# The modulation of a two-block transformer kernel: multiply and add of w_mod rows on GpSimd in place of two-column products on the PE

## The chip, the cores and the metric

The kernel runs on one core of a Trainium2 chip, in float32. The metric is the device time of one execution in microseconds (us). Before the change it is 4600.7 us, the median of 3 runs (4600.06 to 4607.57).

The engines are called as in the profile: PE (matrix products; PEld is its weight load), DVE (VectorE), ACT (ScalarE), POOL (GpSimd) and SP (SyncE, which here only issues DMAs).

## The reference

The model is two transformer blocks on 1024 tokens of width 1024. The first has dilated attention, a convolution mixer and a gated feed-forward. The second has a gated delta rule, a pooling mixer and a convolutional feed-forward, and it is steered by a modulation of its own:

```python
def modulation(cond, w_mod, b_mod):
    m = jax.nn.silu(cond) @ w_mod + b_mod
    return jnp.split(m[..., None, :], N_MOD, axis=-1)

sh1, sc1, gt1, sh2, sc2, gt2 = modulation(c, w_mod, b_mod)
csh1, csc1, cgt1, csh2, csc2, cgt2 = modulation(c_ctx, w_mod, b_mod)
hx = rms_norm_2(x, g_pre_mix) * (1 + sc1) + sh1
hc = rms_norm_2(ctx, g_pre_mix) * (1 + csc1) + csh1
```

`w_mod` is 1024 x 6144, 24 MB. Of the six parts of the second product (`c_ctx`) the model uses only the first two, `csh1` and `csc1`. The modulation depends on `c`, `c_ctx` and the weights alone, and the first place that needs it is the second block's normalisation.

## The kernel before

Everything is put into one list of steps by a planner (class `Plan`). Each engine then walks the list from its first step to its last and emits its part of each (`sync_program`, `pool_program`, `scalar_program`, `vector_program`, `tensor_program`). So each engine's queue has the order of the list, and an instruction that waits holds back all that stands behind it in its queue. Semaphore counts carry the dependences; `begin_phase` makes all engines drain, and GpSimd first waits there for all stores.

**Weights.** All weight blocks of the first block stand in one list (`first_plan`, L2485) and are fetched in that order by SyncE (`fetch`, L246; L1443 to L1446). A block is 512 KB (256 KB for `attn_out`) and lands in one of three raw buffers, taken in turn. The weights of the model's own products are split into two parts, `whi` on ACT (L1795) and `wlo` on DVE (L2008), into one of five pairs of buffers, and every product is three matrix instructions per term. A raw buffer is free again once its `wlo` is made. A modulation block is not split: it is read straight from its raw buffer, which is free only when the reader is done. SyncE waits for the raw buffer before it issues a fetch, so a fetch whose buffer is taken holds back all later fetches and loads on that queue. `prefetch` (L276) runs at most four blocks ahead of the step that takes one.

**Where the modulation stands.** `w_mod` is cut into 48 blocks. `modulate` (L463) takes one at the end of each of the 16 iterations of the first block's mix outputs (`first_mix_outputs`, two halves of 8), of the 22 iterations of the first half of its feed-forward and of the first 10 of the second half (`feed_forward`, L915). In both loops a turn of the raw buffers is one iteration: `conv_out`, `attn_out`, `mod` in the mix loop and gate, up, `mod` in the feed-forward. So `mod` blocks have one raw buffer for themselves there. Before, block j holds 128 columns of all 1024 rows:

```python
mods = [("mod", mod[:, :, j * P:(j + 1) * P], KD, P, False) for j in range(6 * KD)]
```

The step makes eight products of a 128x128 weight with the two columns of `context` (silu of `c` and of `c_ctx`), summed in one PSUM bank (L1630, the helper `product` at L1595), and DVE adds the bias (L2034). The raw buffer is free when PE is through.

**Around it.** A mix iteration is 24 products of `conv_out` and 12 of `attn_out`, each of 512 columns, and four DVE operations that merge them with gates loaded by SyncE (`gate_load`). After the 8 iterations of a half come the `mix_out` products (`project_rows`), beside which the other half's convolution is normalised, and the residual (`add_residual`): on POOL's queue each of its four tiles loads x (L1553), waits for DVE's last operation on the tile, and issues the store (L1555). In the list, the residual of a half stands between that half's last modulation block and the next half's first. A feed-forward iteration is 48 products of 512 columns, then, after each half, the down products and a residual of the same kind. POOL computes nothing in these stages: its queue holds loads and stores there.

Of the kernel before, what the change touches and what calls it, by code (L numbers as in the profile page):

```python
# [9 lines left out]
ALU = mybir.AluOpType  # L10
# [3 lines left out]
P = 128  # L14
S = 1024
D = 1024
KD = D // P
# [133 lines left out]
class Plan:  # L151
# [311 lines left out]
    def modulate(self):  # L463
        if self.taken == len(self.blocks) or self.blocks[self.taken][0] != "mod":
            return
        j = self.mods
        self.mods += 1
        block = self.weights_take("mod")
        b, st = self.project("mod", "mod", 2, [(block.hi[:, k, :], self.context[:, k, :]) for k in range(KD)],
                             [block.ready, self.context_ready], dve=1, dst=self.mod[:, j, :],  # L470
                             shift=self.v_b_mod[:, j:j + 1].to_broadcast([P, 2]))
        self.weights_done(block, st.full)
        self.release(b, st.dve_done)
        self.mod_ready = [st.dve_done]

    def modulated_gain(self, col, gain, index, n):
        st = self.add("mod_gain", "mod", dve=n, ready=self.mod_ready, gain=gain,
                      pairs=[(col[:, m, :], self.mod[:, index * KD:(index + 1) * KD, m]) for m in range(n)])
        return [st.dve_done]
# [240 lines left out]
    def first_mix_outputs(self, free):  # L720
# [9 lines left out]
        assert self.cursor == end  # L730
        self.add("row_load", src=broadcast(a["g_post_mix"], D), dst=gain[:, :], free=latest(free), sem="in_gain")
# [768 lines left out]
def pool_program(pool, plan, sems):  # L1500
    w = Once(pool, sems)
    for st in plan.steps:
# [65 lines left out]
        elif kind == "prep_lower":  # L1568
# [5 lines left out]
            pool.tensor_tensor(st.m["vb"][:, :, :], st.v3, st.vb_scale, ALU.mult).then_inc(done, 1)  # L1574
        elif kind == "prep_first":
# [13 lines left out]
def tensor_program(pe, plan, sems):  # L1589
# [19 lines left out]
    for st in plan.steps:  # L1609
# [14 lines left out]
        elif kind in ("glu_gate", "glu_up", "gate", "v", "qk", "conv_out_mm", "attn_out_mm", "ffn_gate", "ffn_up", "ffn_side",  # L1624
                      "z", "qkv", "pool", "pool_mix", "conv_mean", "mod"):
# [4 lines left out]
            product(st.y, st.terms).then_inc(sems[st.full[0]], 1)  # L1630
        elif kind == "toep":
# [367 lines left out]
def vector_program(dve, plan, sems):  # L1999
    w = Once(dve, sems)  # L2000
    for st in plan.steps:
# [30 lines left out]
        elif kind == "mod":  # L2032
            w.wait_ge(*st.full)
            dve.tensor_tensor(st.dst, st.y, st.shift, ALU.add).then_inc(sems["mod_dve"], 1)  # L2034
        elif kind == "mod_gain":
            for token in st.ready:
                w.wait_ge(*token)
            for col, scale in st.pairs:
                dve.scalar_tensor_tensor(col, scale, 1.0, st.gain, ALU.add, ALU.mult).then_inc(sems["mod_dve"], 1)
# [445 lines left out]
def first_plan(a):  # L2485
# [18 lines left out]
    mods = [("mod", mod[:, :, j * P:(j + 1) * P], KD, P, False) for j in range(6 * KD)]  # L2504
# [40 lines left out]
def schedule(nc, ctx, arg, scratch, out):  # L2545
# [10 lines left out]
    free = p.begin_phase(p.after_half)  # L2556
# [53 lines left out]
```

## Time and profile before

| | before |
|---|---|
| median of 3 runs | 4600.7 us |
| profiled execution, its own time | 4603.9 us |
| its span | 4602.1 us |
| PE busy, share of the span | 3937.7 us, 86% |
| DVE busy | 2042.7 us, 44% |
| ACT busy | 1237.8 us, 27% |
| POOL busy | 348.9 us, 8% |
| PE's share of the chain that ended last | 53% |
| mean granted clock of PE | 0.918 |
| first mix half, second mix half | about 1299 to 1385 us, 1464 to 1557 us |
| feed-forward iterations, first and second half | 1615 to 1910 us, from 2037 us on |

Busy time leaves out waits and the issuing of DMAs. Times in rows are us from the start of the span, durations in groups are ns. A matrix instruction's duration in the trace is longer than the distance to the next one, since they overlap; the distance is what counts for the time. The word after `<-` in brackets is what ended an idle time.

### The profile page before, as it was taken

To read this page: it belongs to the slowest core of one execution; us is meant where nothing else is said; L and a number is where in the kernel's file an instruction comes from. 1 tells how busy PE (TensorE), PEld (TensorE's weight loads), DVE (VectorE), ACT (ScalarE), POOL (GpSimd) and SP (SyncE) were. 2 spreads that over 40 slices of the span, in tenths; PEclk is the share of its full clock that TensorE was granted. 3 is DMA by queue.
4 is the path that set the end of the run, shared out by engine and by line. 5 is a ranking of instruction groups with operands and counts; after the bars stand their busy time and mean duration, and the time that the engine had idled before them with its cause. 6 is when DMAs were issued, how large, how long until landed. Compare 5 with 4: busy or idle time off the path is not lost.

```text
span 4602.1 us, 47616 instructions
## 1 busy us (share of the span) xinstructions
PE 3937.7 (86%) x19523; PEld 3249.1 (71%) x19523; DVE 2042.7 (44%) x3431; ACT 1237.8 (27%) x1911; POOL 348.9 (8%) x405
## 2 busy tenths in 40 slices
PE   2799998998677999999995997688888569999997
PEld 2577876876455778878874776577777458877875
DVE  3464424434564432333344553544444544444542
ACT  2033233233323222322223321212111222232321
POOL 1000000100000000000000000333332000000000
PEclk8898898898788999999997996799999789999998
DMA  3321121121253544434333221200000332233322
GB/s 91 54 64 43 56 61 41 54 61 47 80 155 120 169 133 124 143 109 129 109 106 110 82 67 64 71 19 19 10 19 24 97 124 79 82 110 120 100 92 73
DMA packets 419052, 381.01 MB, mean 83 GB/s; under 512 B 15846, under 2 KB 344155, under 8 KB 418836
## 3 DMA queue, kind: packets, MB, share of 16 engines
q1 hardware_dynamic: 395444, 301.06, 21.8%
q0 software_dynamic: 23392, 76.90, 5.7%
q8 instruction: 155, 2.54, 0.2%
q14 instruction: 61, 0.50, 0.0%
HBM read 323.18 MB, written 54.72 MB: 82 GB/s over the span
## 4 chain that ended last, share of the span: by engine, by line
PE 53%; DVE 9%; DMA 5%; ACT 3%; issue 2%; POOL 2%; POOLq 0%; SPq 0%; DVEq 0%; ACTq 0%
PE bank L1595 31%; PE bank L1677 12%; PE bank L1600 8%; DMA x<-scratch_x 2%; POOL C L1581 1%; DVE x L2176 1%; PE bank L1606 1%; DVE wlo L2008 1%; DMA x<-in_x_dram 1%; DVE T L2351 1%; ACT whi L1795 1%; DVE bank L2173 1%; DVE acc L2238 0%; DMA conv<-scratch_conv 0%; PE bank L1768 0%
## 5 line engine op out<-in xcount | busy, mean ns | idle before, releaser
L2008 DVE TENSOR_TENSOR wlo<-raw,whi 128x1024 fp32r<-128x1024 f32 (+1 forms) x421 | 504.3, 1202 | 1019.6 <-ACT whi L1795 1018.4
L1595 PE MATMUL bank<-half_hi,whi 128*128 128x512 f32 x1664 | 666.1, 400 | 35.9 <-DVE wlo L2008 17.0
L1595 PE MATMUL bank<-half_hi,wlo 128*128 128x512 f32 x1664 | 662.6, 398 | 0.0
L1595 PE MATMUL bank<-half_lo,whi 128*128 128x512 f32 x1664 | 661.4, 397 | 0.0
L1795 ACT ACTIVATE whi<-raw 128x1024 fp32r<-128x1024 f32 (+1 forms) x421 | 433.6, 1035 | 564.3 <-PE bank L1677 293.3
L1595 PE MATMUL bank<-h_hi,whi 128*128 128x512 f32 x1024 | 419.5, 410 | 6.0 <-DVE h_lo L2031 6.0
L1595 PE MATMUL bank<-h_hi,wlo 128*128 128x512 f32 x1024 | 411.0, 401 | 0.0
L1595 PE MATMUL bank<-h_lo,whi 128*128 128x512 f32 x1024 | 410.6, 401 | 0.0
L1595 PEld LDWEIGHTS bank<-half_hi,whi 128*128 128x128 f32 x1664 | 316.7, 190 | 110.4 <-issue 20.8
L1595 PEld LDWEIGHTS bank<-half_lo,whi 128*128 128x128 f32 x1664 | 316.8, 190 | 73.4
L1595 PEld LDWEIGHTS bank<-half_hi,wlo 128*128 128x128 f32 x1664 | 315.7, 190 | 72.0
L2068 DVE SCALAR_TENSOR_TENSOR conv<-u,vec,conv 128x1024 f32<-128x1024 f32 x240 | 307.9, 1283 | 6.4
L1677 PE MATMUL bank<-whi,a_hi 128*128 128x512 f32 x704 | 282.6, 401 | 12.5 <-issue 12.5
L1677 PE MATMUL bank<-wlo,a_hi 128*128 128x512 f32 x704 | 280.0, 398 | 0.0
L1677 PE MATMUL bank<-whi,a_lo 128*128 128x512 f32 x704 | 280.0, 398 | 0.0
L1595 PEld LDWEIGHTS bank<-h_hi,whi 128*128 128x128 f32 x1024 | 200.0, 195 | 53.8 <-issue 10.7
L1595 PEld LDWEIGHTS bank<-h_hi,wlo 128*128 128x128 f32 x1024 | 198.4, 194 | 45.0
L1595 PEld LDWEIGHTS bank<-h_lo,whi 128*128 128x128 f32 x1024 | 199.1, 194 | 42.5 <-issue 0.5
L1595 PE MATMUL bank<-v,turned 128*128 128x65 f32 x560 | 101.3, 332 | 81.3 <-ACT turned L1843 80.7
L1677 PEld LDWEIGHTS bank<-whi,a_hi 128*128 128x128 f32 x704 | 133.4, 190 | 44.5 <-issue 13.4
L1595 PEld LDWEIGHTS bank<-v,turned 128*128 128x128 f32 x560 | 92.3, 245 | 95.8 <-ACT turned L1843 95.4
L1677 PEld LDWEIGHTS bank<-wlo,a_hi 128*128 128x128 f32 x704 | 133.3, 189 | 32.4
(348 smaller groups left out, 5940.0 us busy)
## 6 DMA issues: line engine op xcount, KB each, us to landing
raw<-in_w_in_dram SPq DMA_DIRECT2D x92, 512.0 KB, 3.9
raw<-in_w_ffn_in_dram SPq DMA_DIRECT2D x88, 512.0 KB, 5.3
raw<-in_w_up_dram SPq DMA_DIRECT2D x88, 512.0 KB, 3.8
raw<-in_w_mod_dram SPq DMA_DIRECT2D x48, 512.0 KB, 3.9
raw<-in_w_ffn_out_dram SPq DMA_DIRECT2D x44, 512.0 KB, 3.8
raw<-in_w_down_dram SPq DMA_DIRECT2D x44, 512.0 KB, 3.4
scratch_x<-x POOLq DMA_DIRECT2D x24, 512.0 KB, 2.9
x<-scratch_x SPq DMA_DIRECT2D x24, 512.0 KB, 3.9
```

What stands on the lines that cost most here:

```text
L1581: pool.tensor_tensor(st.m["C"][:, :, :], st.m["L"][:, :, :], st.level, ALU.mult).then_inc(sems[f"{st.sem}_pool"], 1)
L1595: done = pe.matmul(out, lhsT, rhs, start=n == 0, stop=n == len(terms) - 1)
L1600: done = pe.matmul(bank[:, h * P:(h + 1) * P], lhsT, rhs, start=True, stop=True)
L1606: done = pe.transpose(bank[:width, n * P:n * P + rows], piece, ident[:rows, :rows])
L1677: done = pe.matmul(st.banks[t][:, :], a, b, start=st.first and n == 0, stop=st.last and n == len(terms) - 1)
L1795: act.activation(st.hi, st.raw, ACT.Copy).then_inc(sems["weight_act"], 1)
L2008: dve.tensor_tensor(st.lo, st.raw, st.hi.bitcast(F32), ALU.subtract).then_inc(sems["weight_dve"], 1)
L2068: dve.scalar_tensor_tensor(st.acc, src, weight, st.acc, ALU.mult, ALU.add).then_inc(done, 1)
L2173: dve.scalar_tensor_tensor(bank[:, :], bank[:, :], inv, st.gain[:, cols], ALU.mult, ALU.mult).then_inc(done, 1)
L2176: dve.tensor_tensor(st.x[:, cols], st.x[:, cols], bank[:, :], ALU.add).then_inc(done, 1)
L2351: dve.tensor_tensor(x, x, st.banks[n][:, :], ALU.subtract).then_inc(done, 1)
```

## The change

`w_mod` is fetched in blocks of two row groups (2 x 128 rows) by 512 columns, again 48 blocks of 512 KB, now 12 groups of columns with four blocks each. For each of the two row groups of a block, POOL multiplies the 128x512 weights with the column of `context` (one scalar for each partition) into `mod_tmp`, and adds that to an accumulator of 128x512 (the first time it copies). This is done for both conditions in the first four groups of columns, 16 blocks that are the 16 of the mix loop, and for `c` alone in the other eight. So a block is 8 POOL instructions in the mix loop and 4 in the feed-forward, 256 in all, each of which waits for the one before it. After the fourth block of a group, PE sums the accumulators over the partitions with one-column products (8 or 4, with the constant 1/1024), and DVE scales by 1024 and adds the bias: 64 products and 12 DVE operations in all. There is one accumulator for each condition, so the next group's first block waits for PE's sums. The raw buffer of a block is free when POOL is through with it. In the step list all stands where it stood. The accumulators lie behind the buffers of the first block's halves, and the feed-forward's tiles begin behind them.

```diff
--- before.py
+++ after.py
@@ -463,18 +463,31 @@
     def modulate(self):
         if self.taken == len(self.blocks) or self.blocks[self.taken][0] != "mod":
             return
-        j = self.mods
+        c, kp = divmod(self.mods, KD // 2)
         self.mods += 1
         block = self.weights_take("mod")
-        b, st = self.project("mod", "mod", 2, [(block.hi[:, k, :], self.context[:, k, :]) for k in range(KD)],
-                             [block.ready, self.context_ready], dve=1, dst=self.mod[:, j, :],
-                             shift=self.v_b_mod[:, j:j + 1].to_broadcast([P, 2]))
-        self.weights_done(block, st.full)
-        self.release(b, st.dve_done)
-        self.mod_ready = [st.dve_done]
+        pair = (0, 1) if c < 2 * KD // 4 else (0,)
+        acc = [self.acc[m][c % len(self.acc[m])] for m in pair]
+        st = self.add("mod", "mod", pool=4 * len(pair), ready=latest(block.ready, self.context_ready), first=kp == 0,
+                      acc=[x[:, :] for x in acc], before=None if kp == 0 else self.mod_last,
+                      free=latest(*[self.acc_free[x.name] for x in acc]) if kp == 0 else [],
+                      terms=[[(m, block.hi[:, k, :], self.context[:, 2 * kp + k, m:m + 1]) for m in pair] for k in range(2)], tmp=self.mod_tmp[:, :])
+        self.mod_last = st.pool_done
+        self.weights_done(block, self.mod_last)
+        if kp == KD // 2 - 1:
+            b, bank_free = self.take()
+            y = self.bank[b][:, 0:8].rearrange("p (j m) -> p j m", m=2)
+            st = self.add("mod_sum", "modsum", dve=1, bank_free=bank_free, full=self.full(b), acc_done=self.mod_last,
+                          sums=[(y[:, j, m:m + 1], acc[m][:, j * P:(j + 1) * P], self.mean[:, 0:1]) for j in range(4) for m in pair],
+                          mean_ready=self.mean_ready, dst=self.mod[:, 4 * c:4 * c + 4, 0:len(pair)], y=y[:, :, 0:len(pair)],
+                          shift=self.v_b_mod[:, 4 * c:4 * c + 4].unsqueeze(2).to_broadcast([P, 4, len(pair)]))
+            self.release(b, st.dve_done)
+            for x in acc:
+                self.acc_free[x.name] = [st.full]
+            self.mod_ready = [st.dve_done]
 
     def modulated_gain(self, col, gain, index, n):
-        st = self.add("mod_gain", "mod", dve=n, ready=self.mod_ready, gain=gain,
+        st = self.add("mod_gain", "modsum", dve=n, ready=self.mod_ready, gain=gain,
                       pairs=[(col[:, m, :], self.mod[:, index * KD:(index + 1) * KD, m]) for m in range(n)])
         return [st.dve_done]
 
@@ -728,6 +741,10 @@
         self.cursor = end - KD * (HALF + 2) * 4
         conv = self.place("conv", [P, KD, HALF + 2])
         assert self.cursor == end
+        self.acc = [[self.place(f"mod_acc{i}", [P, HALF])] for i in range(2)]
+        self.mod_tmp = self.place("mod_tmp", [P, HALF])
+        self.acc_free = {x.name: latest(free) for group in self.acc for x in group}
+        self.after_mod = self.cursor
         self.add("row_load", src=broadcast(a["g_post_mix"], D), dst=gain[:, :], free=latest(free), sem="in_gain")
         gain_ready = self.count("in_gain", 16)
         oT = [(self.place(f"oT{h}_hi", [P, 4, HALF], F32R), self.place(f"oT{h}_lo", [P, 4, HALF], F32R)) for h in range(2)]
@@ -1572,6 +1589,24 @@
                 w.wait_ge(*token)
             pool.tensor_tensor(st.m["kbe"][:, :, :], st.k3, st.kbe_scale, ALU.mult).then_inc(done, 1)
             pool.tensor_tensor(st.m["vb"][:, :, :], st.v3, st.vb_scale, ALU.mult).then_inc(done, 1)
+        elif kind == "mod":
+            done, n = sems["mod_pool"], st.pool
+            for token in latest(st.ready, st.free):
+                w.wait_ge(*token)
+            if st.before:
+                w.wait_ge(*st.before)
+            for k, terms in enumerate(st.terms):
+                for m, weight, column in terms:
+                    if st.first and k == 0:
+                        pool.tensor_scalar(st.tmp, weight, column, None, ALU.mult).then_inc(done, 1)
+                        w.wait_ge("mod_pool", n + 1)
+                        pool.tensor_copy(st.acc[m], st.tmp).then_inc(done, 1)
+                    else:
+                        pool.tensor_scalar(st.tmp, weight, column, None, ALU.mult).then_inc(done, 1)
+                        w.wait_ge("mod_pool", n + 1)
+                        pool.tensor_tensor(st.acc[m], st.acc[m], st.tmp, ALU.add).then_inc(done, 1)
+                    n += 2
+                    w.wait_ge("mod_pool", n)
         elif kind == "prep_first":
             w.wait_ge(*st.lower)
             pool.tensor_tensor(st.m["C"][:, :, :], st.m["L"][:, :, :], st.level, ALU.mult).then_inc(sems[f"{st.sem}_pool"], 1)
@@ -1622,12 +1657,19 @@
                 w.wait_ge(*token)
             turns(st.bank, st.pieces).then_inc(sems[st.full[0]], 1)
         elif kind in ("glu_gate", "glu_up", "gate", "v", "qk", "conv_out_mm", "attn_out_mm", "ffn_gate", "ffn_up", "ffn_side",
-                      "z", "qkv", "pool", "pool_mix", "conv_mean", "mod"):
+                      "z", "qkv", "pool", "pool_mix", "conv_mean"):
             for token in st.ready:
                 w.wait_ge(*token)
             for token in st.bank_free:
                 w.wait_ge(*token)
             product(st.y, st.terms).then_inc(sems[st.full[0]], 1)
+        elif kind == "mod_sum":
+            w.wait_ge(*st.acc_done)
+            for token in latest(st.bank_free, st.mean_ready):
+                w.wait_ge(*token)
+            for y, acc, column in st.sums:
+                done = product(y, [(acc, column)])
+            done.then_inc(sems[st.full[0]], 1)
         elif kind == "toep":
             w.wait_ge("in_table", 16)
             w.wait_ge(*st.hot_ready)
@@ -2029,14 +2071,14 @@
                 dve.tensor_tensor(st.src4, st.src4, st.s4, ALU.add).then_inc(done, 1)
             w.wait_ge("norm_act", st.act + 1)
             dve.tensor_tensor(st.lo, st.src4, st.hi.bitcast(F32), ALU.subtract).then_inc(done, 1)
-        elif kind == "mod":
-            w.wait_ge(*st.full)
-            dve.tensor_tensor(st.dst, st.y, st.shift, ALU.add).then_inc(sems["mod_dve"], 1)
+        elif kind == "mod_sum":
+            w.wait_ge(*st.full)
+            dve.scalar_tensor_tensor(st.dst, st.y, float(D), st.shift, ALU.mult, ALU.add).then_inc(sems["modsum_dve"], 1)
         elif kind == "mod_gain":
             for token in st.ready:
                 w.wait_ge(*token)
             for col, scale in st.pairs:
-                dve.scalar_tensor_tensor(col, scale, 1.0, st.gain, ALU.add, ALU.mult).then_inc(sems["mod_dve"], 1)
+                dve.scalar_tensor_tensor(col, scale, 1.0, st.gain, ALU.add, ALU.mult).then_inc(sems["modsum_dve"], 1)
         elif kind == "glu_up":
             w.wait_ge(*st.full)
             w.wait_ge(*st.sig_ready)
@@ -2501,7 +2543,7 @@
     name, slot, j = GATES[-1]
     plan += column_blocks(w, name, [(GA0, GC0)[slot] + j * P])
     mod = a["w_mod_2"][0].rearrange("(k p) n -> p k n", p=P)
-    mods = [("mod", mod[:, :, j * P:(j + 1) * P], KD, P, False) for j in range(6 * KD)]
+    mods = [("mod", mod[:, k:k + 2, c:c + HALF], 2, HALF, False) for c in range(0, 6 * D, HALF) for k in range(0, KD, 2)]
     for _ in range(2):
         for j in range(KD):
             plan += column_blocks(a["w_conv_out"][0], "conv_out", [j * P])
@@ -2553,7 +2595,7 @@
     p.first_mix_projections(free)
     free = p.begin_phase(floor)
     x1 = p.first_mix_outputs(free)
-    free = p.begin_phase(p.after_half)
+    free = p.begin_phase(p.after_mod)
     p.add("row_load", src=broadcast(a["g_post_ffn"], D), dst=p.post[:, :], free=latest(free), sem="in_post")
     post_ready = p.count("in_post", 16)
```

## Rows read from the trace of the kernel before

**Rows 1.** The page, part 1: busy us of each engine, share of the span, instructions.

```profile
PE 3937.7 (86%) x19523; PEld 3249.1 (71%) x19523; DVE 2042.7 (44%) x3431; ACT 1237.8 (27%) x1911; POOL 348.9 (8%) x405
```

**Rows 2.** Windows of the second mix half and first feed-forward half (busy us, clock, DMA share, GB/s).

```profile
core 0: us, PE busy (x) PEld busy (x) DVE busy (x) ACT busy (x) POOL busy (x), PEclk, DMA share, GB/s
...
1464.00:1558.00 94.00, 84.88 (x416) 71.21 (x416) 45.98 (x77) 19.47 (x33) 3.72 (x7) 0.93 0.57 173
...
1651.00:1911.00 260.00, 259.41 (x1279) 216.62 (x1279) 79.41 (x104) 65.36 (x81) 0.00 (x0) 0.99 0.45 121
```

**Rows 3.** The tile `context`: count, duration ns min/median/max, first and last start.

```profile
L1595 PE MATMUL bank<-context,raw x768: 165/251/251, 1308.9 to 2175.7; 128*128 128x2 f32 x192
```

**Rows 4.** Timeline of SyncE's issues (start us, us of issuing) in mix and feed-forward.

```profile
1295.12 0.98 SPq L1464 DMA_DIRECT2D sg<-scratch_gates  x2
...
1506.56 0.38 SPq L1446 DMA_DIRECT2D raw<-in_w_mod_dram  x1
1506.98 0.58 SPq L1446 DMA_DIRECT2D raw<-in_w_conv_out_dram  x1
...
1516.64 0.38 SPq L1446 DMA_DIRECT2D raw<-in_w_mod_dram  x1
...
1703.41 0.37 SPq L1446 DMA_DIRECT2D raw<-in_w_mod_dram  x1
1703.82 1.28 SPq L1446 DMA_DIRECT2D raw<-in_w_ffn_in_dram  x2
...
1716.34 0.37 SPq L1446 DMA_DIRECT2D raw<-in_w_mod_dram  x1
```

**Rows 5.** Groups of GpSimd's instructions (count | busy us, mean ns | idle before).

```profile
L1581 POOL TENSOR_TENSOR C<-L,levels 128x512 f32<-128x512 f32 x100 | 127.0, 1270 | 218.9 <-DVE T L2351 205.7 <-DVE W L2344 13.2
...
L1573 POOL TENSOR_TENSOR kbe<-kv,bcol 128x512 f32<-128x512 f32 x20 | 22.2, 1111 | 107.3 <-DVE attnT L2367 86.1 <-ACT E L1977 12.9 <-DMA kv<-scratch_qkv 6.7
...
L1509 POOL MEMSET mean<- 128x128 f32 x1 | 0.2, 205 | 0.3 <-POOLq L2596 0.3
...
L2596 POOL MEMSET const-float32-1.0<- 128x1 f32 x1 | 0.1, 99 | 0.0
```

**Rows 6.** Timeline of VectorE and GpSimd in the delta rule, two pairs.

```profile
3105.28 0.68 DVE L2342 TENSOR_TENSOR T<-ident,C 128x512 f32<-128x512 f32 x1
...
3105.44 1.65 POOL L1577 TENSOR_TENSOR C<-L,levels 128x512 f32<-128x512 f32 x1 [5.58 <-DVE L L2336]
...
3115.43 0.69 DVE L2351 TENSOR_TENSOR T<-T,bank 128x512 f32<-128x512 f32 x1 [0.20 <-PE bank L1600]
...
3116.26 1.27 POOL L1581 TENSOR_TENSOR C<-L,levels 128x512 f32<-128x512 f32 x1 [5.37 <-DVE T L2351]
```

**Rows 7.** Groups by form, 1495 to 1557 us: VectorE's half of a weight split.

```profile
L2008 DVE TENSOR_TENSOR wlo<-raw,whi 128x1024 fp32r<-128x1024 f32 x8 | 9.8, 1225 | 28.3 <-ACT whi L1795 28.3
```

**Rows 8.** DMA issues of two weights: KB each, median us from issue to landing.

```profile
raw<-in_w_mod_dram SPq DMA_DIRECT2D x48, 512.0 KB, 3.9
...
raw<-in_w_down_dram SPq DMA_DIRECT2D x44, 512.0 KB, 3.4
```

**Rows 9.** Timeline of GpSimd: last residual store of two halves, the next phase's first load.

```profile
1489.96 0.54 POOL L1555 DMA_DIRECT2D scratch_x<-x  x1 [7.00 <-DVE x L2176]
...
1645.02 0.53 POOL L1549 DMA_DIRECT2D post<-in_g_post_ffn_dram  x1 [4.93 <-POOLq L1507]
...
2062.63 0.54 POOL L1555 DMA_DIRECT2D scratch_x<-x  x1 [7.36 <-DVE x L2176]
```

**Rows 10.** Timeline of PE: the last modulation products of each mix half.

```profile
1383.20 1.84 PE L1595 MATMUL bank<-context,raw 128*128 128x2 f32 x16
...
1555.12 1.84 PE L1595 MATMUL bank<-context,raw 128*128 128x2 f32 x16
```

**Rows 11.** Timeline of the feed-forward: a weight split, and where two halves' second iterations end.

```profile
1649.96 0.50 PE L1595 MATMUL bank<-half_hi,whi 128*128 128x512 f32 x1 [0.49 <-DVE wlo L2008]
...
1710.21 1.23 DVE L2008 TENSOR_TENSOR wlo<-raw,whi 128x1024 fp32r<-128x1024 f32 x1 [6.27 <-ACT whi L1795]
...
2070.68 1.84 PE L1595 MATMUL bank<-context,raw 128*128 128x2 f32 x16
```

## The prediction

> **What bounds the kernel now.** I read the page first: GpSimd is all but empty [rows 1], so the question is what its new work is paced by. Then the windows of the stages that hold the modulation. In the steady feed-forward PE is busy for 259 of 260 us at a granted clock of 0.99 (the 2.4 GHz level), and in the second mix half for 85 of 94 us [rows 2]. Both stages are bound by PE. The tile `context` then shows what can be taken from PE: 768 instructions, 16 for each of the 48 blocks, so two for each product [rows 3]; a block's 16 take 1.84 us [rows 10]. Last, SyncE's queue shows the order that the change leans on: in the mix loop the fetch of a `mod` block stands directly ahead of the next `conv_out` fetch, and one turn takes 10.08 us; in the feed-forward it stands ahead of the next gate and up, and a turn takes 12.93 us [rows 4]. Today the `mod` fetch is released by PE, once in each turn.
>
> **What is removed.** On PE, 48 x 1.84 = 88.3 us. The 48 DVE additions lie beside PE and count for nothing; if that cover went, the twelve new DVE operations, as small, would replace them.
>
> **What is added to PE.** 64 one-column products: as the two-column ones, two instructions each, 0.115 us apiece (1.84/16). A sum of eight products is 1.84 us, of four 0.92 us; four of the one, eight of the other, 14.7 us. The PE balance alone would be -73.6 us. It is not the sum, since the released buffer now hangs on GpSimd.
>
> **The pace of a block on GpSimd.** A `mod` fetch waits until GpSimd is through with the block before it, since these blocks have one raw buffer. A turn is then: fetch, landing, GpSimd's chain, next fetch. Its terms in the mix loop:
> - Landing 3.9 us, the row of the old shape [rows 8]. The new pieces are longer; the `down` blocks, of that shape, land in 3.4 us, which I take as the lower bound.
> - Four additions with two inputs: 1.27 us each as in the delta rule's 128x512 products [rows 5], 5.08 us.
> - Four multiplications of one input by a scalar. No row has one. The nearest from above is the 128x512 product whose second operand is a repeated column, 1.04 to 1.11 us; from below a write alone: 0.205 us for 128 columns and 0.099 for one, which extended to 512 gives 0.53 us [rows 5]. I take 0.7, nearer the lower since only one input streams: 2.8 us.
> - Each of the eight waits for the one before. From the end of a DVE operation (3115.43 + 0.69) to the start of the GpSimd operation it releases is 0.14 us [rows 6]; eight times, and once more at the landing: 1.26 us.
> - DVE beside it. The first pair of rows 6 shows a GpSimd product of 1.65 us, 0.38 over the undisturbed one, that began inside a DVE operation with two inputs in SBUF. Each mix turn has one such DVE operation of 1.23 us [rows 7] and three of 128x512, about 0.69 us [rows 6]; of these 3.3 us I take a little under half, 1.4 us, since GpSimd works about two thirds of a turn and will block DVE as often as it is blocked; bounds 0 and 3.3.
>
> Sum: 3.9 + 5.08 + 2.8 + 1.26 + 1.4 = 14.4 us a turn, of which GpSimd's own part is 10.4; bounds 11.9 and 17.7. A group's first block has copies for two additions, 1.1 us less. PE needs 10.08 - 1.84 = 8.2 us a turn plus 0.5 for its share of a sum. So GpSimd's chain, not PE, sets the mix loop, and `conv_out`, behind the `mod` fetch, comes late for PE.
>
> The Trainium skill (GPSIMD Engine Reference, section Engine selection) speaks against this change: elementwise work with two inputs is about twice as slow there as on VectorE, work with one input about as fast as the lane rate. The rows agree on the first part (1.27 us against 0.69 us). By the second, an estimate of 0.43 us per multiplication (512 elements at the page's 1.2 GHz) would put the turn at 13.3 us and the whole change at +9 us instead of the sum below.
>
> **Mix, first half.** The first block lies there early. The second block's fetch follows the gate loads at 1295.12 + 0.98 = 1296.1 [rows 4]. Seven turns, one of them a group's first: 7 x 14.4 - 1.1 = 99.7, so GpSimd ends at 1395.8, and PE's sum (0.14 + 1.84) at 1397.8. Before, PE was through at 1385.0 [rows 10]. The third `mix_out` block needs that raw buffer, and the load for the convolution's normalisation stands behind it, so the stage after shifts whole: **+12.8 us**.
>
> **Mix, second half.** On GpSimd's queue the block stands behind the residual of the first half, which blocks it until the last store, at 1490.5 before [rows 9], 1503.3 with the shift. Then 9.3 for the first block and 7 x 14.4 - 1.1 for the rest: 1612.3, with the sum 1614.3, against 1557.0 [rows 10]. **+57.3 us** in all, the first shift included. The fetches, the gate loads and `mix_out` behind are late with it; what waits for them is PE.
>
> **Feed-forward.** Half the instructions: 2 x (1.27 + 0.7) + 4 x 0.14 + 0.5 for DVE = 5.0 us, and with landing and handoff 9.0 us a turn, under PE's 12.93 - 1.84 = 11.1. Here PE stays the bound. In these coordinates (before the shift) GpSimd is held by the residual and the phase change until 1645.6 [rows 9]; the first block takes 3.9 us, then the next `mod` fetch goes and the third gate behind it at 1650.0. A gate is ready 7.6 us after its issue (1703.82 to 1711.44 [rows 4, 11]), so PE's third iteration begins at 1657.6, not 1649.96 [rows 11]: +7.7. Twenty iterations then save 1.84 each, five sums cost 0.92: -24.5 us. In the second half the residual holds GpSimd until 2063.2 [rows 9]; the two blocks that complete a group end at 2068.2 and 2077.2, and PE waits there for its sum: 2078.3 against 2072.5 [rows 11], +5.8. Eight iterations and two sums: -14.7 + 1.8. So -7.1, together **-31.6 us**.
>
> **Sum.** 57.3 - 31.6 = +25.7 us. The profiled execution took 4603.9 us, 3.2 over the median, so 4629.6 of its kind and **4626 us** as a median. One us of the turn is worth about 15 us (7 turns and one first block after the residual, 7 before it). No change would need a turn of 12.7 us.
>
> **Rivals.**
> 1. *GpSimd's chain is nearly hidden, and PE's saving shows.* For it: at the lower bounds of multiplication, landing and DVE the turn is 11.9 us. Then the mix costs 57.3 - 15 x 2.5 = +19.8 us, the feed-forward gives 31.6, and the time is 4589 us. It decides from a turn under 12.1 us. Against it: all three must be at their ends, and the wait behind the residual stays. Chance 0.12.
> 2. *The two cancel*: a turn of 12.1 to 13.3 us, 4592 to 4610 us, about 4601. Chance 0.16.
> 3. *DVE and GpSimd lock each other out at every meeting.* The whole 3.3 us of two-input DVE work falls on the chain, and the turn is 16.3 us with the other terms as taken: +28 us more, 4655 us. For it: the 1.65 us row; against it: the 100 products of the other line average 1.27 us [rows 5]. Chance 0.14. The Trainium skill (SBUF — State Buffer, section Who interferes with whom) states such a lock for a DVE instruction with two SBUF inputs against a GpSimd instruction that reads; the long row agrees in direction.
> 4. *The change doesn't free PE in the feed-forward*, because three 512 KB fetches a turn cannot come faster than every 12.93 us. Then only the mix's loss is left, 4658 us. Against it: 121 GB/s there, 173 GB/s in the mix half [rows 2]. Chance 0.04.
>
> The forecast, a turn of 13.3 to 16 us, has 0.54.
>
> **Numbers.** A difference under 0.2% (9 us) cannot be told from none here. Faster 0.12 (rival 1), same 0.16 (rival 2), slower 0.72 (forecast, rivals 3 and 4). The range reaches from just past rival 1's value, 4588, to a turn of 16.8 us, 4662, which takes in rivals 3 and 4; the upper bound of all terms at once, 17.7 us, would be 4676 and is left out. The likeliest case's own range is 4610 to 4650.
>
> **What would show it.** Right: in the second mix half SyncE's `mod` fetches lie 13 to 16 us apart and are released by GpSimd; PE idles about 5 us a turn, by the weight split or by GpSimd before a sum; feed-forward fetches of gates lie 11.1 us apart. Wrong: GpSimd multiplications well under 0.6 us or additions that differ from 1.27 us, `mod` fetches under 12 us apart, feed-forward iterations that stay at 12.9 us, or DVE operations of the split stretched beyond 1.23 us so that PE waits for DVE in the feed-forward as well.

## The result, and the profile after

The changed kernel takes 4692.07 us (median of 4 runs, 4688.59 to 4694.01) where the one before takes 4601.32 us (4 runs, 4600.06 to 4607.57): 90.8 us slower, ratio 1.0194, 95% interval 1.0176 to 1.0211. The forecast was 4626 us with a range up to 4662. The direction was right, the loss was 3.5 times as large.

The page of after, first the engines (as in [rows 1]), then the largest shares of the chain that ended last, by line:

```profile
PE 3896.8 (83%) x18883; PEld 3200.8 (68%) x18883; DVE 2075.1 (44%) x3395; ACT 1237.8 (26%) x1911; POOL 756.5 (16%) x661
...
PE bank L1630 27%; PE bank L1719 12%; PE bank L1635 8%; POOL mod_tmp L1605 3%; POOL mod_acc L1607 2%; DMA x<-scratch_x 2%; DMA raw<-in_w_mod_dram 2%; POOL C L1616 1%; PE bank L1641 1%; DVE x L2218 1%; DVE T L2393 1%; DVE bank L2215 1%; DMA x<-in_x_dram 1%; DVE wlo L2050 1%; PE bank L1810 1%
```

GpSimd is busy for 756.5 us instead of 348.9. The change put 408 us of work there to take 41 us of busy time from PE. Its multiplications and additions are now 3% and 2% of the chain that decides, and the `mod` fetches another 2%.

Windows of after over the second mix half and the first feed-forward half, with the columns of [rows 2]:

```profile
core 0: us, PE busy (x) PEld busy (x) DVE busy (x) ACT busy (x) POOL busy (x), PEclk, DMA share, GB/s
1529.00:1673.00 144.00, 72.75 (x262) 58.15 (x263) 38.78 (x49) 17.17 (x23) 102.74 (x65) 0.71 0.33 98
1762.00:2004.00 242.00, 229.76 (x1000) 186.09 (x1000) 92.31 (x89) 68.94 (x85) 135.51 (x86) 0.98 0.52 145
```

In the second mix half PE is busy for 73 of 144 us; before it was 85 of 94. GpSimd has become the bound there. In the feed-forward PE is still the bound: 230 of 242 us.

Timeline of PE in after: the sums that end the two mix halves, a mix iteration's start, a late feed-forward iteration, two sums of the steady feed-forward and the first sum of its second half. In brackets stands the idle time before a row and what ended it:

```profile
1423.14 3.57 PE L1630 MATMUL bank<-mean,mod_acc 128*128 128x1 f32 x16 [17.59 <-POOL mod_acc L1607]
...
1549.78 0.80 PE L1630 MATMUL bank<-half_hi,whi 128*128 128x512 f32 x1 [15.47 <-DVE wlo L2050]
1550.38 0.63 PE L1630 MATMUL bank<-half_lo,whi 128*128 128x512 f32 x1
1550.80 0.63 PE L1630 MATMUL bank<-half_hi,wlo 128*128 128x512 f32 x1
...
1554.04 0.39 PE L1630 MATMUL bank<-half_lo,whi 128*128 128x512 f32 x1
1554.27 0.39 PE L1630 MATMUL bank<-half_hi,wlo 128*128 128x512 f32 x1
...
1668.77 3.57 PE L1630 MATMUL bank<-mean,mod_acc 128*128 128x1 f32 x16 [17.52 <-POOL mod_acc L1607]
...
1771.61 0.80 PE L1630 MATMUL bank<-half_hi,whi 128*128 128x512 f32 x1 [10.07 <-DVE wlo L2050]
...
1842.04 0.95 PE L1630 MATMUL bank<-mean,mod_acc 128*128 128x1 f32 x8
...
1887.51 0.95 PE L1630 MATMUL bank<-mean,mod_acc 128*128 128x1 f32 x8
...
2174.30 1.86 PE L1630 MATMUL bank<-mean,mod_acc 128*128 128x1 f32 x8 [9.37 <-POOL mod_acc L1607]
```

The first mix half ends at 1423.14 + 3.57 = 1426.7 us, 41.7 later than before; the second at 1672.3, 115.4 later (before: 1385.0 and 1557.0, [rows 10]). At the end of the span the lag is 84.7 us (4686.8 against 4602.1). Where the 30.7 between were given back is seen at the last residual store of each feed-forward half. In the changed kernel:

```profile
2156.29 0.54 POOL L1572 DMA_DIRECT2D scratch_x<-x  x1 [6.57 <-DVE x L2218]
...
2558.01 0.54 POOL L1572 DMA_DIRECT2D scratch_x<-x  x1 [6.54 <-DVE x L2218]
```

Before, the store of the first half is at 2062.63 [rows 9], that of the second here:

```profile
2464.56 0.54 POOL L1555 DMA_DIRECT2D scratch_x<-x  x1 [6.70 <-DVE x L2176]
```

So the lag is 93.7 us after the first half and 93.5 after the second. The balance is a loss of 115.4 in the mix, a gain of 21.9 up to the end of the feed-forward, nearly all of it in the first half, and 8.8 us behind it, in stages whose instructions the change leaves as they were.

SyncE's timeline in the second mix half of after, the answer to [rows 4]:

```profile
1540.90 0.38 SPq L1463 DMA_DIRECT2D raw<-in_w_mod_dram  x1
1541.33 0.47 SPq L1463 DMA_DIRECT2D raw<-in_w_conv_out_dram  x1
...
1559.86 0.38 SPq L1463 DMA_DIRECT2D raw<-in_w_mod_dram  x1
...
1578.63 0.38 SPq L1463 DMA_DIRECT2D raw<-in_w_mod_dram  x1
...
1597.47 0.38 SPq L1463 DMA_DIRECT2D raw<-in_w_mod_dram  x1
...
1612.56 0.38 SPq L1463 DMA_DIRECT2D raw<-in_w_mod_dram  x1
...
1649.99 0.38 SPq L1463 DMA_DIRECT2D raw<-in_w_mod_dram  x1
```

A turn takes 18.6 to 19.0 us, and 15.1 where the block is a group's first. From 1540.90 to 1649.99 there are six turns in 109.1 us, 18.2 on average. The prediction's terms give 14.2 for the same six (6 x 14.4 - 1.1, through 6).

The chain of waits over one of these turns names every piece of it (start us, us, what):

```profile
1540.90 4.67 DMA raw<-in_w_mod_dram
...
1545.73 1.57 POOL mod_tmp L1605
1547.31 0.07 issue
1547.38 1.28 POOL mod_acc L1607
1548.65 0.09 issue
1548.74 2.95 POOL mod_tmp L1605
...
1551.76 1.70 POOL mod_acc L1607
...
1553.55 1.90 POOL mod_tmp L1605
...
1555.52 1.30 POOL mod_acc L1607
...
1556.90 1.58 POOL mod_tmp L1605
...
1558.55 1.29 POOL mod_acc L1607
1559.86 4.47 DMA raw<-in_w_mod_dram
```

There is no PE in it. It is a closed loop of one fetch and eight GpSimd instructions, and four multiplications (L1605) are its largest part: 8.0 of 18.96 us.

The tile `mod_tmp` in after (count, duration in ns min/median/max, first and last start):

```profile
L1605 POOL TENSOR_SCALAR mod_tmp<-raw,context x112: 1562/1568/3467, 1225.2 to 2261.7; 128x512 f32<-128x512 f32 x112
L1607 POOL TENSOR_TENSOR mod_acc<-mod_acc,mod_tmp x112: 1259/1292/2327, 1226.9 to 2264.2; 128x512 f32<-128x512 f32 x112
...
L1603 POOL COPY mod_acc<-mod_tmp x16: 609/609/1511, 1222.2 to 2226.1; 128x512 f32<-128x512 f32 x16
```

The addition costs what [rows 5] had for a product with two inputs. The multiplication, one input and a scalar for each partition, costs more than the addition: 1.56 us at the least.

### The profile page after: what moved, and what is told of

Its sections match the earlier page's. It is cut to its first block, busy times and chain, and to the rows that moved or that the text cites. A ratio compares the mean times of both kernels' runs of the same rounds, so it can differ in the third digit from the quotient of the medians.

```text
span 4686.8 us, 46567 instructions
## 1 busy us (share of the span) xinstructions
PE 3896.8 (83%) x18883; PEld 3200.8 (68%) x18883; DVE 2075.1 (44%) x3395; ACT 1237.8 (26%) x1911; POOL 756.5 (16%) x661
## 4 chain that ended last, share of the span: by engine, by line
PE 49%; DVE 8%; POOL 7%; DMA 6%; ACT 2%; issue 2%; POOLq 0%; SPq 0%; DVEq 0%; ACTq 0%
PE bank L1630 27%; PE bank L1719 12%; PE bank L1635 8%; POOL mod_tmp L1605 3%; POOL mod_acc L1607 2%; DMA x<-scratch_x 2%; DMA raw<-in_w_mod_dram 2%; POOL C L1616 1%; PE bank L1641 1%; DVE x L2218 1%; DVE T L2393 1%; DVE bank L2215 1%; DMA x<-in_x_dram 1%; DVE wlo L2050 1%; PE bank L1810 1%
## 5 line engine op out<-in xcount | busy, mean ns | idle before, releaser
L2050 DVE TENSOR_TENSOR wlo<-raw,whi 128x1024 fp32r<-128x1024 f32 (+1 forms) x421 | 525.2, 1255 | 955.0 <-ACT whi L1837 953.7
L1719 PE MATMUL bank<-whi,a_hi 128*128 128x512 f32 x704 | 282.9, 402 | 14.1 <-issue 14.1
L1605 POOL TENSOR_SCALAR mod_tmp<-raw,context 128x512 f32<-128x512 f32 x112 | 215.8, 1926 | 225.2 <-DMA raw<-in_w_mod_dram 217.7
L1616 POOL TENSOR_TENSOR C<-L,levels 128x512 f32<-128x512 f32 x100 | 126.9, 1269 | 220.9 <-DVE T L2393 206.6
```

The costliest lines, as they stand in the source:

```text
L1605: pool.tensor_scalar(st.tmp, weight, column, None, ALU.mult).then_inc(done, 1)
L1616: pool.tensor_tensor(st.m["C"][:, :, :], st.m["L"][:, :, :], st.level, ALU.mult).then_inc(sems[f"{st.sem}_pool"], 1)
L1719: done = pe.matmul(st.banks[t][:, :], a, b, start=st.first and n == 0, stop=st.last and n == len(terms) - 1)
L2050: dve.tensor_tensor(st.lo, st.raw, st.hi.bitcast(F32), ALU.subtract).then_inc(sems["weight_dve"], 1)
```

## The experiments

**1. The new way in the feed-forward alone (hybrid).** The 16 blocks of the mix loop go back to PE, in their old shape.

```diff
+        if self.mods < 2 * KD:
+            j = self.mods
+            self.mods += 1
+            block = self.weights_take("mod")
+            b, st = self.project("mod_pe", "modsum", 2, [(block.hi[:, k, :], self.context[:, k, :]) for k in range(KD)],
...
-    mods = [("mod", mod[:, k:k + 2, c:c + HALF], 2, HALF, False) for c in range(0, 6 * D, HALF) for k in range(0, KD, 2)]
+    mods = [("mod", mod[:, :, j * P:(j + 1) * P], KD, P, False) for j in range(2 * KD)]
+    mods += [("mod", mod[:, k:k + 2, c:c + HALF], 2, HALF, False) for c in range(2 * D, 6 * D, HALF) for k in range(0, KD, 2)]
```

> The 16 blocks of the mix loop go back to two-column products on the PE; the 32 of the feed-forward stay on GpSimd. Theory (the loss sits in the mix loop, where the chain fetch, landing, eight GpSimd instructions paces a turn; the feed-forward gains as forecast): the mix halves end where they ended before (about 1385 and 1557 us), the feed-forward keeps its gain of about 31 us, so about 4570 us. Rival (GpSimd's work slows VectorE through SBUF everywhere, and the weight split comes late): the feed-forward gain stays under 15 us and the time is 4585 to 4600 us.

Measured: 4580.91 us against 4600.35, ratio 0.9958, interval 0.9942 to 0.9975. So the feed-forward's part alone is a gain of 19.4 us by the medians, 25.3 by the spans (4576.8 against 4602.1), and the loss is the mix loop's. Of the 25.3, 2.2 lie ahead of the feed-forward and 6.6 behind it (last residual store 2445.90 against 2464.56), in stages with the same instructions; the feed-forward itself gives 16.4. That is half of the prediction's 31.6, and PE's timeline in this kernel shows a part of the difference:

```profile
1639.70 0.79 PE L1641 MATMUL bank<-half_hi,whi 128*128 128x512 f32 x1 [9.88 <-DVE wlo L2061]
...
1658.32 0.79 PE L1641 MATMUL bank<-half_hi,whi 128*128 128x512 f32 x1 [10.36 <-DVE wlo L2061]
...
2045.76 0.79 PE L1641 MATMUL bank<-half_hi,whi 128*128 128x512 f32 x1 [7.76 <-DVE wlo L2061]
...
2062.92 1.86 PE L1641 MATMUL bank<-mean,mod_acc 128*128 128x1 f32 x8 [8.84 <-POOL mod_acc L1618]
```

Each half has two late starts: its second iteration, and the third (or its first sum), which waits for GpSimd after the residual. The kernel before has only the first of the two, in its own timeline of PE:

```profile
1640.67 0.80 PE L1595 MATMUL bank<-half_hi,whi 128*128 128x512 f32 x1 [7.18 <-DVE wlo L2008]
...
2063.53 0.80 PE L1595 MATMUL bank<-half_hi,whi 128*128 128x512 f32 x1 [6.58 <-DVE wlo L2008]
```

**2. The same, with the blocks two iterations later in each half (skip).** No block stands behind the first two iterations of a feed-forward half; all 32 still fit, 20 in the first half and 12 in the second.

```diff
-            if between:
+            if between and j >= 2:
                 plan.append(between.pop(0))
```

> As hybrid, and the 32 blocks stand behind the iterations 2 to 21 of the first feed-forward half and 2 to 13 of the second, instead of 0 to 21 and 0 to 9. Theory (at each half's start GpSimd's queue is held by the residual's stores, and the third gate's fetch waits behind the modulation fetch): the two late starts, 7.7 and 5.8 us as forecast, vanish, and the feed-forward gains some 45 us in all: about 4555 us. Rival (the late starts come from the weight split on a VectorE busy with the residual): no better than hybrid by more than 4 us.

Measured: 4543.47 us (4539.95 to 4544.76), ratio 0.9873, interval 0.9858 to 0.9888. This is the fastest version, 57 us under the kernel before and 149 under the changed one. The other timeline of PE, for comparison with the one above (starts of the two second iterations):

```profile
1645.52 0.79 PE L1641 MATMUL bank<-half_hi,whi 128*128 128x512 f32 x1 [3.50 <-DVE wlo L2061]
...
2028.86 0.50 PE L1641 MATMUL bank<-half_hi,whi 128*128 128x512 f32 x1 [2.51 <-DVE wlo L2061]
```

Of the waits of 9.88, 10.36, 7.76 and 8.84 us, 3.50 and 2.51 are left: 30.8 us less, most of the 37.4 us between the two kernels. The edit removes the wait behind the residual, and it also shortens one that the kernel before already has (7.18 and 6.58 us), presumably since the first iterations' weights no longer share queue and buffers with a block (no run separates the two). That part, 7.8 us of waiting, might be had without GpSimd: no run moves the blocks of the kernel before two iterations back. Four turns take 45.47 us here (sums at 1692.78 and 1738.25) as in the changed kernel, so the steady state is the same.

**3. The new way in the mix loop alone (reverse).** The mirror of 1: the condition is `self.mods >= 2 * KD`, and the blocks of the feed-forward have the old shape.

> The counterpart of hybrid: the 16 blocks of the mix loop on GpSimd as in the changed kernel, the 32 of the feed-forward as two-column products on the PE. Theory (loss and gain lie in separate loops and add up): the mix halves end as late as in the changed kernel, +115 us, the feed-forward runs as before, so about 4715 us. Rival (the loops share a cost, such as the late residual or the phase change): less than 4700 us, the changed kernel's loss being partly made in the feed-forward.

Measured: 4706.68 us against 4601.94, ratio 1.0228, interval 1.0198 to 1.0258. Loss and gain add up: +104.7 here and -19.4 in experiment 1 make +85.3, against +90.8 for the change as a whole. The mix loop is the place of the loss. The time lies between the two that were expected: the mix ends 112.2 us late (1669.14 against 1556.96), near the theory, but the lag is 106.1 after the feed-forward (2570.66 against 2464.56) and 103.3 at the end, though nothing was taken from PE there. So by this run 6 us of the 21.9 that the changed kernel gains up to the end of the feed-forward are not the new way's, and about 16 are, as in experiment 1.

**4. Two raw buffers of their own for the mix blocks (own).** The fetch of a block then need not wait until GpSimd is through with the one before it, and `conv_out` behind it is not held.

```diff
+        ring = self.mod_ring if not split and self.mods_fetched < 2 * KD else self.raw_ring
+        self.mods_fetched += not split
-        i, raw, raw_free = self.raw_ring.next()
+        i, raw, raw_free = ring.next()
...
+        self.mod_ring = Ring("modraw", [self.place(f"modraw{i}", [P, 1024]) for i in range(2)], free)
```

> As the changed kernel, but the 16 modulation blocks of the mix loop have two buffers of their own, so that one can land while GpSimd works on the other. Theory (fetch and landing are part of the turn): a turn falls from 18.7 to about 14.3 us, GpSimd is busy nearly without a gap, and the kernel is some 55 to 65 us faster than the changed one, about 4630 us. Rival (VectorE and the PE set the turn, GpSimd only fills it): the turn stays at 18 us or more and the time within 15 us of 4692.

Measured: 4641.96 us, ratio 1.0088, interval 1.0068 to 1.0109; 50 us of the 91 are gone. The landing leaves the loop: five turns from 1519.63 to 1591.51 us take 14.4 us on average instead of 18.2, nearly GpSimd's eight instructions alone (18.96 - 4.83 = 14.1 in the turn shown above). PE still waits 19.30 us before the first half's sum. So the buffer and the queue are about half of the loss, and GpSimd's own pace is the other half.

**5. Multiplication by a constant (immediate).** It leaves out the column of `context`: every weight is multiplied by 0.5. The instruction is the same, without a scalar read from memory.

```diff
-                        pool.tensor_scalar(st.tmp, weight, column, None, ALU.mult).then_inc(done, 1)
+                        pool.tensor_scalar(st.tmp, weight, 0.5, None, ALU.mult).then_inc(done, 1)
```

> As the changed kernel, but each multiplication is by the constant 0.5 in the place of the column's scalar in SBUF; the sums are then not those of the model, all else is left. Theory A (the scalar read from SBUF for each partition is what makes a multiplication 1.56 us): it falls to 0.6 to 0.8 us, a turn to about 15 us, and the time to about 4640 us. Theory B (the operation itself costs 1.56 us on this engine): 1.56 us stays, and the time within 10 us of 4692.

Measured: 4670.28 us in one run. Its tile `mod_tmp`:

```profile
L1605 POOL TENSOR_SCALAR mod_tmp<-raw x112: 1487/1494/2462, 1223.5 to 2238.6; 128x512 f32<-128x512 f32 x112
```

The scalar from memory costs 0.075 us (1562 to 1487 ns). The other 1.49 us are left with a constant too. The time fell by 22 us all the same, more than was expected for this case and about what the turn explains: 17.0 us on average over the six turns instead of 18.2. Only 0.3 us of that 1.2 are the four multiplications by themselves. In the turn from 1532.85 us the stretching beside VectorE (see experiment 8) and the landing are shorter as well: the four multiplications take 7.21 us in all, the additions 5.16, and the fetch up to the first multiplication 4.47, against 8.00, 5.57 and 4.83. Why is not shown.

**6. The multiplication as a product with two inputs (repeat).** The second one is the column, repeated over the 512 elements: the form of the 1.04 us rows that the prediction took for an upper neighbour.

```diff
-                        pool.tensor_scalar(st.tmp, weight, column, None, ALU.mult).then_inc(done, 1)
+                        pool.tensor_tensor(st.tmp, weight, column.to_broadcast([P, HALF]), ALU.mult).then_inc(done, 1)
```

> As the changed kernel, but each multiplication is a two-input product with the column repeated along the row, as the delta rule's GpSimd products have it, in the place of the multiplication by a scalar. Theory (the multiplication is the mis-sized term): it falls from 1.56 to 1.04 us undisturbed, a turn of the mix loop from 18.7 to about 16.6 us, and the time by some 30 us to about 4660 us. Rival (any multiplication costs this engine 1.5 us on these tiles): no change.

Measured: 4652.60 us against 4601.94, ratio 1.0110, interval 1.0081 to 1.0140, so 39.5 us less than the changed kernel, with the same arithmetic. Its tile `mod_tmp`:

```profile
L1605 POOL TENSOR_TENSOR mod_tmp<-raw,context x112: 1038/1040/2112, 1222.3 to 2218.8; 128x512 f32<-128x512 f32 x112
L1607 POOL TENSOR_TENSOR mod_acc<-mod_acc,mod_tmp x112: 1260/1302/2204, 1223.4 to 2219.9; 128x512 f32<-128x512 f32 x112
```

A product with two inputs is a third shorter than one with a scalar. The turn is 15.6 us.

**7. One condition instead of two in the mix loop (one).** It leaves out the accumulation for `c_ctx`; the context's modulation is then that of `c`. A mix block is four instructions, as in the feed-forward.

```diff
-        pair = (0, 1) if c < 2 * KD // 4 else (0,)
+        pair, out = (0,), ((0, 1) if c < 2 * KD // 4 else (0,))
```

> As the changed kernel, but GpSimd accumulates for c alone in the mix loop too, four instructions a block for eight, and the PE sums that one accumulator twice; the modulation of the context is then that of c. Theory (the turn is the sum of the chain): GpSimd's part halves, a turn falls from 18.7 to about 11.7 us, and the time by some 100 us to about 4590 us. Rival (a large part of the turn is waiting for the residual and for the sums): a gain under 70 us.

Measured: 4614.31 us in one run, 78 us less. In the second half a turn is 11.5 us. In the first half six turns from 1295.31 to 1378.74 us average 13.9, beginning at 17.1 and ending at 12.1, so there GpSimd is not all that paces SyncE's queue. The loop is what costs; where it gets short, something else in the first half takes over a part.

**8. VectorE without its two-input split (nolo).** It leaves out the low part of every split weight, for which VectorE writes zeros.

```diff
-                dve.tensor_tensor(st.lo, st.raw, st.hi.bitcast(F32), ALU.subtract).then_inc(sems["weight_dve"], 1)
+                dve.memset(st.lo.bitcast(F32), 0.0).then_inc(sems["weight_dve"], 1)
```

> As the changed kernel, but VectorE's part of a weight split only writes zeros, which takes its two inputs in SBUF away; the low parts of the weights are left out. Theory (a GpSimd instruction that meets a VectorE operation with two inputs in SBUF waits for its end): the mean multiplication falls from 1.93 us toward the undisturbed 1.56, to 1.65 us or less, the turn to about 17.3 us, the time by some 15 to 25 us. Rival (the stretched ones come from landing DMAs or from the PE's reads): the mean stays above 1.85 us and the turn at 18.5 us.

Measured: 4663.75 us in one run, 28 us less. First the group of the multiplications in the changed kernel, by the page (count | busy us, mean ns | idle before):

```profile
L1605 POOL TENSOR_SCALAR mod_tmp<-raw,context 128x512 f32<-128x512 f32 x112 | 215.8, 1926 | 225.2 <-DMA raw<-in_w_mod_dram 217.7
```

Then the same group without VectorE's two-input split:

```profile
L1605 POOL TENSOR_SCALAR mod_tmp<-raw,context 128x512 f32<-128x512 f32 x112 | 185.3, 1654 | 219.9 <-DMA raw<-in_w_mod_dram 212.4
```

The mean falls from 1926 to 1654 ns, with 1.56 as the floor; the longest falls from 3467 to 2160 ns. So most of the stretching comes from VectorE's half of the weight split. The edit takes away its inputs and also shortens it, from 1.23 to 0.91 us; no run separates the two. A turn is 16.2 us. How one instruction is stretched is seen in the changed kernel's timeline of both engines:

```profile
1410.82 2.84 DVE L2050 TENSOR_TENSOR wlo<-raw,whi 128x1024 fp32r<-128x1024 f32 x2 [12.38 <-ACT whi L1837]
...
1411.54 3.47 POOL L1605 TENSOR_SCALAR mod_tmp<-raw,context 128x512 f32<-128x512 f32 x1
```

The second multiplication begins inside VectorE's pair, which ends at 1413.66, and takes 3.47 us: 1.35 after VectorE's end, less than the 1.56 it needs alone, but by 0.2 only. It stood still for nearly all of the overlap.

In the turn shown above it is the same (the second multiplication, 1548.74 us in the chain), beside this pair:

```profile
1548.44 1.88 DVE L2050 TENSOR_TENSOR wlo<-raw,whi 128x1024 fp32r<-128x1024 f32 x2 [15.60 <-ACT whi L1837]
```

**The runs against the loop.** The prediction had 1 us of a turn as worth about 15 us. Six turns of the second mix half on average (five in own), and the time against the changed kernel's 4692.07 (one run each of immediate, nolo and one):

| kernel | turn, us | turn less | x 15 | time less, us |
|---|---|---|---|---|
| immediate | 17.0 | 1.2 | 18 | 21.8 |
| nolo | 16.2 | 2.0 | 29 | 28.3 |
| repeat | 15.6 | 2.6 | 38 | 39.5 |
| own | 14.4 | 3.8 | 57 | 50.1 |
| one | 11.5 | 6.7 | 100 | 77.8 |

Five different edits move along the same line until the turn nears what PE needs.

## Why the prediction was wrong in size

**Bounds: right.** PE bounds the feed-forward, GpSimd bounds the mix, `conv_out` comes late behind the `mod` fetch. Forecast and measurement have the same mechanism, and of the rivals 1, 2 and 4 fall: the turn of the mix halves was 18.2 us and not 13.3 or less, and the feed-forward did run at PE's pace.

**The step that failed: the turn of 14.4 us, by its term for the four multiplications.** Against the turn shown above (1540.90 to 1559.86):

| term | taken, us | measured, us | difference |
|---|---|---|---|
| fetch and landing, with handoff | 4.04 | 4.83 | +0.8 |
| four multiplications, undisturbed | 2.8 | 6.28 (4 x 1.57) | +3.5 |
| four additions, undisturbed | 5.08 | 5.16 (4 x 1.29) | +0.1 |
| the other eight handoffs | 1.12 | 0.56 | -0.6 |
| VectorE beside it | 1.4 | 2.13 (8.00 + 5.57 - 6.28 - 5.16) | +0.7 |
| sum | 14.4 | 18.96 | +4.5 |

"Nearer the lower since only one input streams" was the wrong choice, and the bound itself was wrong: 1.56 us lies far above the 1.04 to 1.11 us that the prediction took for the upper end. The measured 4692 us lie beyond even the 4676 us that the prediction had with all its terms at their upper bounds. A row of another kind of instruction, however near in shape, was no bound. Experiment 5 shows that the scalar's address is not the reason (0.075 us), experiment 6 that the arithmetic isn't (1.04 us for the same product in another form). By the Trainium skill (GPSIMD Engine Reference, section Engine selection) work with one input runs there about at the lane rate, an estimate of 0.43 us; the trace does not agree for a multiplication by a scalar, at 1.56 us, nor quite for a copy, at 0.61 us.

Over the six turns the average is 18.2 against 14.2 us: 4.0 more. At 15 us each that is +60, and the mix's 57.3 + 60 = 117 meets the measured 115.4: the structure of this part holds, its price did not. That the whole sum then comes out too, 25.7 + 60 = 86 where the spans differ by 84.7, is luck, since the feed-forward's term was wrong as well (below).

**VectorE beside it, rival 3: half right.** GpSimd does stand still (1411.54, experiment 8), but a turn pays 2.1 us for it and not 3.3. In the turn shown each of VectorE's four instructions with two inputs in SBUF meets one of GpSimd, and GpSimd waits only for what is left when its own begins: the VectorE instructions end 1.59, 0.55 and 0.45 us after the starts at 1548.74, 1551.76 and 1553.55, together 2.6. The Trainium skill (SBUF — State Buffer, section Who interferes with whom) calls the ports that the two engines share an exclusive lock, and has a VectorE instruction with two inputs in SBUF contend there with a GpSimd instruction that reads; the row of 3.47 us agrees to 0.2 us.

**Mix: +12.8 and +57.3 forecast, +41.7 and +115.4 measured.** Within it a small term failed as well: the sum of eight one-column products (16 instructions) takes 3.57 us, not 1.84. It follows an idle time of 17.5 us, and the granted clock from 1423.00 to 1426.80 us is 0.50, the lower of the two levels, 1.2 GHz.

**Feed-forward: -31.6 forecast, about -16 measured.** This term failed too. Up to the residual's last store the changed kernel gains 21.7 us by the end of the first half, where 24.5 were forecast, and 0.2 in the second, where 7.1 were; by experiment 3 some 6 us of the first are not the new way's, and experiment 1 gives 15.5 and 0.9. The steady turn is as forecast: 45.47 us for four turns and a sum of 0.95 us make 11.13 each, forecast 11.1. What was mis-sized is the edges:
- The late starts: the third iteration +9.5 us (1771.61 against 1649.96 + 112.15, the shift of the half's start, 1726.91 for 1614.76) where 7.7 stood, the second half's sum +10.0 (2176.16 against 2072.52 + 93.66) where 5.8 stood. That is 6.0 us.
- The clock behind these waits, which the sum left out: the granted clock from 2174.30 to 2181.80 us is 0.50. At half pace that is about 3.8 us, an estimate.
- The end of the first half: PE waits 2.27 us before the down products (at 2004.07), where 0.59 us followed the two-column products before (at 1910.80). So taking the last block's products away gained almost nothing.

The rest is open. So is what gave back the 6 us of experiment 3 and the 8.8 us behind the feed-forward. The latter are 6.6 in experiments 1 and 2 and 2.9 in 3, with the same instructions, and no run says how much of it is the difference of two executions; the profiled one of before was 3.2 us over its median. No term of the prediction had them, and they about make up for what the feed-forward lacked.

## What to carry to other kernels

A price that no row has should get a bound from another kind of instruction only with a wide margin: on GpSimd a product by a scalar was dearer than a product with two inputs. Before work is moved to an idle engine, write down the loop that it closes (the fetch, the engine's chain, the next fetch in the same queue and buffer) and compare it with the turn of the stage: the 32 blocks of the feed-forward gained 57 us where the loop fitted under PE's turn and began after the other work of that queue (19 where it began with it), and the 16 of the mix lost over 100 where it did not fit. A wait at a stage's start is worth a look at what the stage's first iterations carry along: to move optional work two iterations back gave 37 us, some of which the kernel before might have had as well.

## What the runs showed of the hardware that was not expected

- On GpSimd, for 128x512 float32 and undisturbed: a multiplication by a scalar for each partition 1.56 us, by a constant 1.49, a product with a repeated column 1.04, an addition of two tiles 1.26 to 1.29, a copy 0.61. A dependent instruction starts 0.07 to 0.09 us after the one before it, where the prediction took 0.14 from a handoff between two engines.
- The first PE products after a long wait run at half the pace. After 15.47 us of idle time they stand 0.43 us apart up to about 1553.8 us, then 0.23 apart (the rows at 1550.38 and 1554.04 above). Windows of after with the columns of [rows 2] show the granted clock of the two stretches, 0.50 and 0.99, so the two levels, 1.2 and 2.4 GHz:

```profile
1549.60:1551.50 1.90, 1.72 (x4) 1.44 (x5) 1.90 (x4) 0.00 (x0) 1.90 (x1) 0.50 0.00 0
1553.80:1555.80 2.00, 2.00 (x10) 1.64 (x9) 0.20 (x1) 0.00 (x0) 1.92 (x2) 0.99 0.00 0
```

- A sum of four products (eight instructions) takes 0.95 us amid other work, at a granted clock of 1.00 (1842.00 to 1843.10 us), and 1.86 us after a wait of 9.37 us, at 0.50 (2174.20 to 2176.30 us).
- A shorter multiplication leaves the stretching about as it was. In experiment 6, in the turn from 1527.63 us, the four multiplications take 4.86 us, 0.7 over their floor of 1.04 each, and the four additions 6.33, 1.2 over theirs of 1.29; in the changed kernel's turn it was 1.7 and 0.4. The additions now bear the larger part.
